# The delta net's gate columns: multiplied beside the second token group, 16 columns at a time, in place of a block of 512-column multiplications

## The chip, the cores and the metric

The kernel runs on one core of one Trainium2 chip. The metric is the device time of one launch in microseconds. TensorE (PE) has two rows in the profile: PE for the multiplications and PEld for the loads of the stationary operand, one load for each multiplication.

## What is computed

The reference is two blocks of two layers each on 512 tokens of width 1024. The change touches only the first block, whose layers (two of them) project the normed input to eleven groups of 512 columns and to 16 narrow columns:

```python
for l in range(DEPTH):                       # DEPTH = 2
    h = rms_norm(x, norm_g[l])
    (gu, gv, gz, rq, rk, rv, rz, dq, dk, dv, dz,
     a_f, b_f, a_b, b_b) = jnp.split(h @ w_in[l], IN_OFFSETS, axis=-1)
    y_a = gmlp_branch(gu, gv, gz, ...)
    y_b = retention_branch(rq, rk, rv, rz, ...)
    y_c = gdn_branch(dq, dk, dv, dz, a_f, b_f, a_b, b_b, ...)
    ...
# in gdn_branch: four heads each way
g_f = -a_rate[0] * jax.nn.softplus(a_f + dtb[0])     # and g_b from a_b
beta_f = jax.nn.sigmoid(b_f)                         # and beta_b from b_b
```

The 16 narrow columns (`a_f b_f a_b b_b`, four each) are the gate columns of the delta net.

## The kernel before

**Operands in halves.** Each float32 operand is kept as a rounded part and a rest (`hh` and `hl` for the activations, `wh` and `wl` for a weight granule, `wab_h` and `wab_l` for the gate columns). A product is three multiplications (`three`, lines 838 to 841): high by high, high by low, low by high. Every one loads its stationary operand, 128x128, and streams up to 512 moving columns into a PSUM bank (`bk[0]` to `bk[7]`).

**Weights** arrive as granules of 128x1024 in four slots. For each granule ScalarE (ACT) rounds it to `wh` (`hi`) and GpSimd (POOL) computes the rest `wl` (`lo`, line 2388, two halves). TensorE waits for `lo_ready` before a granule.

**The start of a layer on TensorE** is written out by hand: 

1. `token_tiles(0)`: the first token group (columns `gv`). The activations are the stationary operand: for each of 8 blocks k of the input width and each of 4 tiles t of 128 tokens, `hh` or `hl` of (k, t) is loaded and 512 weight columns are streamed. The activations are not yet scaled by the norm's root; the copy out of PSUM multiplies each token's row by it (`root[:, 0, t]`). In the middle stand the sums of squares for the norm (`norm_sums`, line 849) and in the next group the four spreads of the root (`norm_row`, line 856).
2. `token_tiles(4)`: the second token group (columns `rv`), 32 pairs (k, t), 96 multiplications.
3. The gate block (lines 945 to 951): for each k one `three` with a 128-column window of `wab_h` or `wab_l` as stationary operand, of which 16 columns are wanted, and the 512 tokens of `hh` and `hl` as moving operand, into bank 5. Here `hh` and `hl` are the normed activations, which ACT (line 1788) and POOL (line 2434) write over the unscaled ones, two k after each granule of the second token group. ACT copies the bank to `ab_rows` (line 1814).
4. Feature tiles 8 to 11 (columns `gu`): weights stationary, 512 tokens moving, 24 multiplications each. After tile 8 four transposes of `ab_rows` (line 957) bring the gate values to tokens by rows in bank 6.
5. Feature tiles 12 onward. After tile 12 come the decay sums (line 964) and after tile 13 `token_mix`, which writes banks 4 to 7.

**VectorE (DVE)** waits for the transposes and computes from them the gates' logarithm arguments (lines 2714 to 2725); ACT takes the exponentials and logarithms behind tile 9 and the granule after it; DVE forms `gdec` for the decay sums.

**POOL** works in this order: `hl` 0, 1, granule 8, `hl` 2, 3, granule 9, `hl` 4, 5, granule 10, `hl` 6, 7, granule 11 (lines 2432 to 2438).

In the rows of the profile `bank<-wh,hh` names the bank, the moving and the stationary operand; `128*128` is the size of the stationary one. In the gate block the moving operand is `hh` or `hl` and the stationary one `wab_h` or `wab_l`.

Of the kernel before, what the change touches and what calls it, by code (L numbers as in the profile page):

```python
# [124 lines left out]
def layer_signals(nc):  # L125
    per = dict(
        x_ready=8, sq_ready=8, sq_added=6, norm_sd=1, norm_rec=1, ht_ready=8, hh_ready=8, hl_ready=8,
        proj_taken=44, wab_hi=1, wab_lo=1, ab_rows=1, ab_done=3, log_args=2, log_done=2,
        g_ready=1, gc_ready=1, norm_spread=2,
        vhat_sd=4, vhat_ready=4, lnvar=4, mix_done=4, y_ready=8, y_gated=8,  # L130
        rope_ready=8,
        lgt_ready=1, back_ready=4, arg_ready=4, mask_ready=4, score_done=16, p_ready=16, o_done=4, o_taken=4,
        gn_var=1, gn_sd=1, gn_ready=4, gn_turned=4,
        conv_ready=12, silu_ready=12, nsq_ready=8, l2_done=8, l2_sd=2, qb_ready=1, delta_arg=1, delta_ready=1,
        kt_done=4, ktok_ready=4, vt_done=4, vtok_ready=4,
        blocks_done=1, blocks_out=2, arg_small=1, exp_small=1, solved=2, gz_ready=4, gz_taken=4,
        rows_done=8, kk_done=4, kq_done=4, ag_ready=8, e_ready=16, lt_ready=8, st_ready=8,
        last_ready=8, qg_ready=8, y0_ready=8, x0_ready=8,
        t_done=8, t_ready=8, u_done=8, inv_ready=12,
        rhs_ready=20, ks_done=24, r_ready=24,  # L140
        vn_done=32, vn_ready=32, s_done=24, s_ready=24, out_done=32, go_sq=4, go_ss=8, go_sd=4, go_rec=4, yc_raw=4,
        z_mul=4,
        yh_ready=12, yl_ready=12, gate_taken=24, merged=24, mh_ready=8, ml_ready=8, xl_ready=8,
        dve_own=DVE_OWN, act_own=ACT_OWN,
    )
    return {k: Signal(nc, k, v) for k, v in per.items()}
# [3 lines left out]
DVE_OWN = 64 + 2 * (SUB - 1)  # L150
# [303 lines left out]
def build(nc, stream, params, consts, consts2, gains, xin, memin, out, n_granules):  # L454
# [72 lines left out]
    ab_rows = sb("ab_rows", [P, T], at=cur[0])  # L527
# [214 lines left out]
    with block:  # L742
# [92 lines left out]
        def _(pe):  # L835
# [27 lines left out]
            with pe.Fori(0, DEPTH) as L:  # L863
# [5 lines left out]
                def inc(ins, sig):  # L869
                    ins.then_inc(s[sig].sem, 1)  # L870
# [22 lines left out]
                def feature_tile(g):  # L893

                    weights(g)
                    taken(g)
                    w = g % SLOTS
                    for k in range(KD):
                        m = three(bk[g % 4], wh[w][:, k * P:(k + 1) * P], wl[w][:, k * P:(k + 1) * P],
                                  hh[:, k], hl[:, k], k == 0, k == KD - 1)  # L900
                    m.then_inc(granule_done, 1)
# [9 lines left out]
                def norm_row():  # L911

                    wait("norm_rec", 1)
                    inc(spread(bk[7], root[:, 0], ident), "norm_spread")

                def token_tiles(g0, between={}):

                    for j in range(4):
# [5 lines left out]
                        for kk, t in order:  # L924
# [10 lines left out]
                            cols = slice(kk * T, (kk + 1) * T)  # L935
                            m = three(bk[t], hh[:, k, t * P:(t + 1) * P], hl[:, k, t * P:(t + 1) * P],
# [8 lines left out]
                wait("wab_lo", 1)  # L945
                wide = [w[:, :, :].rearrange("p a b -> p (a b)") for w in (wab_h, wab_l)]
                for k in range(KD):
                    wait("hl_ready", k + 1)
                    m = three(bk[5], wide[0][:, 16 * k:16 * k + P], wide[1][:, 16 * k:16 * k + P], hh[:, k], hl[:, k],
                              k == 0, k == KD - 1)  # L950
                inc(m, "ab_done")
                for g in range(8, 12):
                    feature_tile(g)
                    if g == 8:
                        wait("ab_rows", 1)
                        for t in range(NT):
                            m = nc.tensor.transpose(bk[6][:, t * P:(t + 1) * P], ab_rows[:, t * P:(t + 1) * P], ident)
                        inc(m, "ab_done")
# [8 lines left out]
                def token_mix():  # L967

                    wait("vhat_ready", 4)
                    wait("gc_ready", 1)  # L970
                    for g in range(4):
# [746 lines left out]
        def _(act):  # L1718
# [42 lines left out]
            with act.Fori(0, DEPTH) as L:  # L1761
# [49 lines left out]
                for g in range(8, 12):  # L1811
                    if g == 8:
                        wait("ab_done", 1)
                        inc(A(ab_rows[:, :], bk[5], ACT.Copy), "ab_rows")
                    act.wait_ge(granule_done, G + g + 1)
                    inc(A(ug[g - 8][:, :], bk[g % 4], ACT.Gelu), "proj_taken")
# [566 lines left out]
        def _(pool):  # L2383
# [24 lines left out]
            with pool.Fori(0, DEPTH) as L:  # L2408
# [23 lines left out]
                for k in range(KD):  # L2432
                    wait("hh_ready", k + 1)
                    inc(TT(hl[:, k], ht[k % 4][:, :], hh[:, k].bitcast(F32), ALU.subtract), "hl_ready")  # L2434
                    if k in (1, 3, 5):
                        lo(8 + k // 2)
# [197 lines left out]
        def _(dve):  # L2634
# [32 lines left out]
            with dve.Fori(0, DEPTH) as L:  # L2667
# [46 lines left out]
                wait("ab_done", 2)  # L2714
                ab = b4[6][:, :, 0:16].rearrange("p t (d x h) -> p t d x h", d=2, x=2)
                g3 = [gtmp[:, i, :].rearrange("p (t d h) -> p t d h", t=NT, d=2) for i in range(3)]
                dh = lambda r: bc(r.rearrange("p (d h) -> p d h", d=2).unsqueeze(1), [P, NT, 2, H])
                flat_beta = beta[:, :, :, :].rearrange("p t d h -> p (t d h)")
                step(V.tensor_scalar(beta[:, :, :, :], ab[:, :, :, 1, :], 0.0, None, ALU.min))
                step(V.tensor_scalar(g3[2], ab[:, :, :, 1, :], 0.0, None, ALU.max))  # L2720
                step(V.tensor_tensor(gtmp[:, 2, :], flat_beta, gtmp[:, 2, :], ALU.subtract))
                for t in range(NT):
                    step(V.tensor_tensor(g3[0][:, t], ab[:, t, :, 0, :], R["dt"].rearrange("p (d h) -> p d h", d=2), ALU.add))
# [9 lines left out]
                wait("ab_done", 3)  # L2733
# [801 lines left out]
```

## Time and profile before

| | |
|---|---|
| median of 3 runs | 2597.67 us (2596.41 to 2597.96) |
| the profiled execution, its own time | 2597.58 us |
| its span | 2595.7 us |
| PE busy | 98% of the span, 12788 multiplications |
| PEld busy | 79% |
| POOL, ACT, DVE busy | 51%, 41%, 40% |
| granted TensorE clock | 0.997 |

The timeline lists instructions with start and length in microseconds. The length of a multiplication runs from its start to its result, so neighbours overlap: 512 columns are shown with 0.39 us while the next one starts 0.23 us later. The pace is read from start to start. The plain float32 multiplications of lines 849 and 964 stand in the trace as two rows each, one for each pass.

### The profile page before, as it was taken

What the parts mean: (1) busy time and instruction counts of PE and PEld (TensorE: products, weight loads), DVE (VectorE), ACT (ScalarE), POOL (GpSimd) and SP (SyncE); (2) the same over time, 40 slices, a digit from 0 to 9 for tenths busy, and PEclk for the clock granted to TensorE, in tenths of its full rate; (3) what the DMA queues carried; (4) which work ended last, traced back from release to release, by engine and by line L of the source; (5) the groups of instructions that cost most, each with busy time, mean ns of one, the idle gap of its engine ahead of it and who ended that gap; (6) DMA issues with size and microseconds to landing.
All of it is one profiled execution on the core that took longest, in us unless ns stands there. A gap on an engine that the chain in (4) does not pass through costs nothing.

```text
span 2595.7 us, 36414 instructions
## 1 busy us (share of the span) xinstructions
PE 2552.3 (98%) x12788; PEld 2049.6 (79%) x12788; DVE 1034.9 (40%) x2185; ACT 1064.1 (41%) x1642; POOL 1328.3 (51%) x1016
## 2 busy tenths in 40 slices
PE   9999999999999999999999999999999989999999
PEld 7878888888778888888876478888887746888887
DVE  6567542114575653114666632111014574211100
ACT  6336453235526453224456433333234463333321
POOL 6424755566533665556742135666456212555553
PEclk9999999999999999999999999999999999999999
DMA  5212113324212212333321113333333101223332
GB/s 193 87 49 82 50 35 97 97 91 132 88 58 66 74 35 72 98 96 115 115 72 33 33 57 90 96 97 97 97 116 112 49 25 57 90 97 97 96 98 73
DMA packets 62366, 215.12 MB, mean 83 GB/s; under 512 B 7312, under 2 KB 10512, under 8 KB 61840
## 3 DMA queue, kind: packets, MB, share of 16 engines
q1 hardware_dynamic: 62224, 213.28, 26.5%
q8 instruction: 83, 1.36, 0.2%
q14 instruction: 59, 0.48, 0.1%
HBM read 211.16 MB, written 2.10 MB: 82 GB/s over the span
## 4 chain that ended last, share of the span: by engine, by line
PE 76%; issue 11%; POOL 8%; DVE 3%; ACT 2%; POOLq 0%; ACTq 0%; DVEq 0%
PE bank L839 19%; PE bank L841 19%; PE bank L840 19%; POOL wl L2388 6%; PE pair L839 2%; PE pair L840 2%; PE pair L841 2%; PE pair L1610 2%; PE bank L1569 1%; PE bank L1570 1%; PE bank L1592 1%; POOL hl L2434 1%; PE pair L1423 1%; PE pair L849 1%; PE bank L1187 1%
## 5 line engine op out<-in xcount | busy, mean ns | idle before, releaser
L2388 POOL TENSOR_TENSOR wl<-raw,wh 128x512 fp32r<-128x512 f32 x766 | 1022.1, 1357 | 1142.5 <-ACT wh L2019 380.7
L839 PE MATMUL bank<-hh,wh 128*128 128x512 f32 x1600 | 632.7, 395 | 0.0
L841 PE MATMUL bank<-hh,wl 128*128 128x512 f32 x1600 | 623.4, 390 | 0.0
L840 PE MATMUL bank<-hl,wh 128*128 128x512 f32 x1600 | 622.9, 389 | 0.0
L841 PEld LDWEIGHTS bank<-hh,wl 128*128 128x128 f32 x1600 | 300.3, 188 | 63.3
L839 PEld LDWEIGHTS bank<-hh,wh 128*128 128x128 f32 x1600 | 300.6, 188 | 60.6 <-issue 0.5
L840 PEld LDWEIGHTS bank<-hl,wh 128*128 128x128 f32 x1600 | 300.7, 188 | 60.1 <-issue 0.5
L2339 ACT CAST wh<-raw 128x1024 fp32r<-128x1024 f32 x120 | 125.7, 1049 | 253.8 <-PE pair L841 140.2
L1780 ACT CAST wh<-raw 128x1024 fp32r<-128x1024 f32 x104 | 109.3, 1052 | 129.7 <-PE bank L841 97.7
L839 PE MATMUL bank<-wh,hh 128*128 128x512 f32 (+2 forms) x352 | 139.5, 396 | 2.9 <-ACT vg L1799 1.6
L2019 ACT CAST wh<-raw 128x1024 fp32r<-128x1024 f32 x84 | 87.0, 1051 | 128.4 <-PE bank L841 109.0
L841 PE MATMUL bank<-wh,hl 128*128 128x512 f32 (+2 forms) x352 | 134.0, 381 | 0.0
L840 PE MATMUL bank<-wl,hh 128*128 128x512 f32 (+2 forms) x352 | 133.6, 380 | 0.0
L2987 DVE TENSOR_TENSOR gs<-gs,bank 128x512 f32<-128x512 f32 x24 | 16.4, 684 | 261.8 <-PE bank L841 261.8
L3361 DVE TENSOR_TENSOR at<-row,bank 128x512 f32<-128x512 f32 x44 | 30.3, 688 | 202.2 <-PE bank L841 199.4
L1968 ACT CAST wh<-raw 128x1024 fp32r<-128x1024 f32 x72 | 75.3, 1046 | 85.0 <-PE pair L841 43.8
L839 PE MATMUL bank<-ah,wh 128*128 (+1 forms) x264 | 102.7, 389 | 0.0
L840 PE MATMUL bank<-al,wh 128*128 (+1 forms) x264 | 102.7, 389 | 0.0
L841 PE MATMUL bank<-ah,wl 128*128 (+1 forms) x264 | 102.7, 389 | 0.0
L1987 ACT ACTIVATE gs<-bank 128x512 f32<-128x512 f32 x48 | 28.8, 600 | 171.0 <-PE bank L841 171.0
L3358 DVE TENSOR_TENSOR at<-row,bank 128x512 f32<-128x512 f32 x44 | 30.3, 688 | 162.7 <-PE bank L841 162.0
L839 PEld LDWEIGHTS bank<-wh,hh 128*128 128x128 f32 x352 | 66.7, 189 | 16.7 <-ACT vg L1799 3.6
(459 smaller groups left out, 4649.6 us busy)
## 6 DMA issues: line engine op xcount, KB each, us to landing
raw<-stream SPq DMA_DIRECT2D x384, 512.0 KB, 3.6
mraw<-memin SPq DMA_DIRECT2D x3, 1024.0 KB, 5.4
par<-params SPq DMA_DIRECT2D x2, 1124.5 KB, 8.9
out<-xT SPq DMA_DIRECT2D x8, 256.0 KB, 2.0
con<-consts SPq DMA_DIRECT2D x1, 1540.0 KB, 14.9
xT<-xin SPq DMA_DIRECT2D x2, 512.0 KB, 4.5
xT<-xin SPq DMA_DIRECT2D x1, 1024.0 KB, 8.4
con<-consts SPq DMA_DIRECT2D x1, 512.0 KB, 3.1
```

Of the source, the lines that this page charges most:

```text
L839: mm(o, ah, bh, start=start, stop=False)
L840: mm(o, ah, bl, start=False, stop=False)
L841: return mm(o, al, bh, start=False, stop=stop)
L1610: x = mm(bk[value_bank(i, phase, a)], vv, pts[a % 2][kb][:, :], start=(kb == 0), stop=(kb == nk - 1))
L1780: nc.scalar.copy(wh[g % SLOTS][:, :], raw[g % SLOTS][:, :]).then_inc(hi_ready, 1)
L1968: nc.scalar.copy(wh[g % SLOTS][:, :], raw[g % SLOTS][:, :]).then_inc(hi_ready, 1)
L1987: A(gs[e][:, :], bk[(e + 1) % 4], ACT.Sigmoid).then_inc(s["gate_taken"].sem, 1)
L2019: nc.scalar.copy(wh[g % SLOTS][:, :], raw[g % SLOTS][:, :]).then_inc(hi_ready, 1)
L2339: nc.scalar.copy(wh[slot][:, :], raw[slot][:, :]).then_inc(hi_ready, 1)
L2388: m = TT(wl[slot][:, c], raw[slot][:, c], wh[slot][:, c].bitcast(F32), ALU.subtract)
L3358: V.tensor_tensor(at_[j][:, :], row[:, :], bk[2 * j], ALU.mult).then_inc(t["f_gate"].sem, 1)
L3361: V.tensor_tensor(at_[j][:, :], row[:, :], bk[2 * j + 1], ALU.mult).then_inc(t["f_up"].sem, 1)
```

## The change

The 16 gate columns are computed inside the second token group. There `hh` (or `hl`) of (k, t) is the stationary operand anyway; the new helper `gate_columns` puts three multiplications with 16 moving columns ahead of the three with 512, into 16 columns for each t of bank 5. The instruction for each multiplication still names its own load. The gate block, the copy to `ab_rows` and the four transposes are gone. The values come out with tokens as rows and without the norm's root, so DVE multiplies by it: 12 small instructions in place of 6. Feature tile 8, which now follows the token group at once, waits for `hl` itself and writes bank 4 in place of bank 0, so that it does not wait for the copies of the `rv` tiles out of banks 0 to 3. POOL computes granule 10's rest behind `hl` 7 instead of behind `hl` 5.

```diff
-                def feature_tile(g):
+                def feature_tile(g, b=None):
                     weights(g)
-                    taken(g)
+                    if b is None:
+                        taken(g)
                     w = g % SLOTS
                     for k in range(KD):
-                        m = three(bk[g % 4], wh[w][:, k * P:(k + 1) * P], wl[w][:, k * P:(k + 1) * P],
+                        if g == 8:
+                            wait("hl_ready", k + 1)
+                        m = three(bk[g % 4 if b is None else b], wh[w][:, k * P:(k + 1) * P], wl[w][:, k * P:(k + 1) * P],
                                   hh[:, k], hl[:, k], k == 0, k == KD - 1)
...
+                def gate_columns(k, t):
+                    if (k, t) == (0, 0):
+                        wait("wab_lo", 1)
+                    o, cols, ts = bk[5][:, 16 * t:16 * t + 16], slice(16 * k, 16 * k + 16), slice(t * P, (t + 1) * P)
+                    mm(o, hh[:, k, ts], wab_h[:, 0, cols], start=(k == 0 and t == 0), stop=False, skip_group_check=True)
+                    mm(o, hh[:, k, ts], wab_l[:, 0, cols], start=False, stop=False, skip_group_check=True)
+                    m = mm(o, hl[:, k, ts], wab_h[:, 0, cols], start=False, stop=(k == KD - 1), skip_group_check=True)
+                    if (k, t) == (KD - 1, NT - 1):
+                        inc(m, "ab_done")
...
+                            if g0 == 4:
+                                gate_columns(k, t)
                             m = three(bk[t], hh[:, k, t * P:(t + 1) * P], hl[:, k, t * P:(t + 1) * P],
...
-                wait("wab_lo", 1)
-                wide = [w[:, :, :].rearrange("p a b -> p (a b)") for w in (wab_h, wab_l)]
-                for k in range(KD):
-                    wait("hl_ready", k + 1)
-                    m = three(bk[5], wide[0][:, 16 * k:16 * k + P], wide[1][:, 16 * k:16 * k + P], hh[:, k], hl[:, k],
-                              k == 0, k == KD - 1)
-                inc(m, "ab_done")
-                for g in range(8, 12):
+                feature_tile(8, 4)
+                for g in range(9, 12):
                     feature_tile(g)
-                    if g == 8:
-                        wait("ab_rows", 1)
-                        for t in range(NT):
-                            m = nc.tensor.transpose(bk[6][:, t * P:(t + 1) * P], ab_rows[:, t * P:(t + 1) * P], ident)
-                        inc(m, "ab_done")
...
-                    if g == 8:
-                        wait("ab_done", 1)
-                        inc(A(ab_rows[:, :], bk[5], ACT.Copy), "ab_rows")
...
-                    if k in (1, 3, 5):
-                        lo(8 + k // 2)
+                    if k in (1, 3, 7):
+                        lo(8 + min(k, 5) // 2)
...
-                step(V.tensor_scalar(beta[:, :, :, :], ab[:, :, :, 1, :], 0.0, None, ALU.min))
-                step(V.tensor_scalar(g3[2], ab[:, :, :, 1, :], 0.0, None, ALU.max))
+                for t in range(NT):
+                    r = root[:, 0, t:t + 1]
+                    step(V.tensor_scalar(beta[:, t], ab[:, t, :, 1, :], r, 0.0, ALU.mult, ALU.min))
+                    step(V.tensor_scalar(g3[2][:, t], ab[:, t, :, 1, :], r, 0.0, ALU.mult, ALU.max))
+                    step(V.scalar_tensor_tensor(g3[0][:, t], ab[:, t, :, 0, :], r, R["dt"].rearrange("p (d h) -> p d h", d=2),
+                                                ALU.mult, ALU.add))
                 step(V.tensor_tensor(gtmp[:, 2, :], flat_beta, gtmp[:, 2, :], ALU.subtract))
...
```

`token_mix` also gets a wait for the copy of tile 8 out of bank 4 (`proj_taken` 9).

Three places in the order of the instructions follow. In the kernel after, `three` stands one line higher (838 to 840), and lines 923 to 925 are those of `gate_columns`. First, TensorE at the start of the second token group, before; `wh_56` and `wl_60` are slot 0's weight halves, the moving operand.

```order
L867 ISA [waits lo_ready]
L839 MATMUL bank<-wh_56,hh 128x512 [waits proj_taken]
L840 MATMUL bank<-wl_60,hh 128x512
L841 MATMUL bank<-wh_56,hl 128x512
L867 REGISTER_ALU
```

The same place on TensorE after:

```order
L866 ISA [waits lo_ready]
L866 REGISTER_ALU [waits proj_taken]
L923 MATMUL bank<-wab_h,hh 128x16 [waits wab_lo]
L924 MATMUL bank<-wab_l,hh 128x16
L925 MATMUL bank<-wab_h,hl 128x16
L838 MATMUL bank<-wh_56,hh 128x512
L839 MATMUL bank<-wl_60,hh 128x512
L840 MATMUL bank<-wh_56,hl 128x512
```

Three multiplications of 16 columns now stand ahead of each three of 512, at all 32 pairs (k, t).

Second, TensorE between the second token group and feature tile 8, before, where the gate block stands; `wh_59` is slot 3, the token group's last granule.

```order
L839 MATMUL bank<-wh_59,hh 128x512
L840 MATMUL bank<-wl_63,hh 128x512
L841 MATMUL bank<-wh_59,hl 128x512
L839 MATMUL bank<-hh,wab_h 128x512 [waits hl_ready,wab_lo]
L840 MATMUL bank<-hl,wab_h 128x512
L841 MATMUL bank<-hh,wab_l 128x512
L839 MATMUL bank<-hh,wab_h 128x512 [waits hl_ready]
```

The same place on TensorE after:

```order
L838 MATMUL bank<-wh_59,hh 128x512
L839 MATMUL bank<-wl_63,hh 128x512
L840 MATMUL bank<-wh_59,hl 128x512
L872 REGISTER_ALU
L838 MATMUL bank<-hh,wh_56 128x512 [waits hl_ready,lo_ready]
L839 MATMUL bank<-hl,wh_56 128x512
L840 MATMUL bank<-hh,wl_60 128x512
L838 MATMUL bank<-hh,wh_56 128x512 [waits hl_ready]
```

The gate block's 24 rows are gone, and the waits for `hl` stand at feature tile 8.

Third, POOL from `hl` 5 on, before (`wl_62` is granule 10's rest; POOL's lines stand two higher in the kernel after):

```order
L2434 TENSOR_TENSOR hl<-ht_85,hh 128x512 [waits hh_ready]
L2423 REGISTER_ALU [waits hl_ready]
L2388 TENSOR_TENSOR wl_62<-raw_54,wh_58 128x512 [waits hi_ready]
L2388 TENSOR_TENSOR wl_62<-raw_54,wh_58 128x512
L2412 REGISTER_ALU
L2434 TENSOR_TENSOR hl<-ht_86,hh 128x512 [waits hh_ready]
L2412 REGISTER_ALU [waits hl_ready]
L2434 TENSOR_TENSOR hl<-ht_87,hh 128x512 [waits hh_ready]
```

The same place on POOL after:

```order
L2436 TENSOR_TENSOR hl<-ht_85,hh 128x512 [waits hh_ready]
L2414 REGISTER_ALU [waits hl_ready]
L2436 TENSOR_TENSOR hl<-ht_86,hh 128x512 [waits hh_ready]
L2414 REGISTER_ALU [waits hl_ready]
L2436 TENSOR_TENSOR hl<-ht_87,hh 128x512 [waits hh_ready]
L2425 REGISTER_ALU [waits hl_ready]
L2390 TENSOR_TENSOR wl_62<-raw_54,wh_58 128x512 [waits hi_ready]
L2390 TENSOR_TENSOR wl_62<-raw_54,wh_58 128x512
```

Granule 10's two halves now stand behind `hl` 7.

## Rows read from the trace of the kernel before

**Rows 1.** The page: busy time, share of the span and instructions.

```profile
PE 2552.3 (98%) x12788; PEld 2049.6 (79%) x12788; DVE 1034.9 (40%) x2185; ACT 1064.1 (41%) x1642; POOL 1328.3 (51%) x1016
```

**Rows 2.** Timeline of PE, gate block of layer 1: start us, us, instruction [idle before <-releaser].

```profile
59.65 0.39 PE L839 MATMUL bank<-hh,wab_h 128*128 128x512 f32 x1
...
65.96 0.50 PE L839 MATMUL bank<-hh,wab_h 128*128 128x512 f32 x1 [0.71 <-POOL hl L2434]
...
66.76 0.39 PE L839 MATMUL bank<-hh,wh 128*128 128x512 f32 x1
```

**Rows 3.** Timeline of PE, end of feature tile 8, the transposes, tile 9.

```profile
71.98 0.40 PE L841 MATMUL bank<-hh,wl 128*128 128x512 f32 x1
72.22 0.60 PE L957 MATMUL pair<-con,ab_rows 128*128 128x128 f32 x4
...
72.89 0.40 PE L840 MATMUL bank<-hl,wh 128*128 128x512 f32 x1
...
75.43 0.39 PE L839 MATMUL bank<-hh,wh 128*128 128x512 f32 x1
```

**Rows 4.** Timeline, layer 1's sums of squares: 16 narrow multiplications between 512-column ones.

```profile
27.32 0.39 PE L841 MATMUL bank<-wh,hl 128*128 128x512 f32 x1
27.32 1.08 PEld L849 LDWEIGHTS pair<-con,ssum 128*128 128x128 f32 x8
...
28.33 0.97 PEld L849 LDWEIGHTS pair<-con,sq 128*128 128x128 f32 x8
...
29.22 0.19 PEld L839 LDWEIGHTS bank<-wh,hh 128*128 128x128 f32 x1
...
29.57 0.40 PE L840 MATMUL bank<-wl,hh 128*128 128x512 f32 x1
```

**Rows 5.** Timeline around the decay sums: four passes with 16 moving columns.

```profile
94.24 0.39 PE L841 MATMUL bank<-hh,wl 128*128 128x512 f32 x1
94.47 0.51 PE L964 MATMUL pair<-gdec,con 128*128 128x16 f32 x4
...
95.15 0.40 PE L840 MATMUL bank<-hl,wh 128*128 128x512 f32 x1
```

**Rows 6.** Second token group's start: PE's tenth multiplication; the first two loads.

```profile
39.37 0.43 PE L839 MATMUL bank<-wh,hh 128*128 128x512 f32 x1
...
37.13 0.19 PEld L839 LDWEIGHTS bank<-wh,hh 128*128 128x128 f32 x1 [1.20 <-ACT vg L1799]
37.24 0.19 PEld L840 LDWEIGHTS bank<-wl,hh 128*128 128x128 f32 x1
```

**Rows 7.** Groups of PEld, shapes apart: total us, mean ns; | idle before.

```profile
L840 PEld LDWEIGHTS bank<-wl,hh 128*128 128x128 f32 x352 | 66.8, 190 | 11.1 <-issue 0.2
L839 PEld LDWEIGHTS bank<-wh,hh 128*128 128x128 f32 x352 | 66.7, 189 | 16.7 <-ACT vg L1799 3.6 <-issue 2.4
```

**Rows 8.** Timeline of ACT and POOL behind the second token group.

```profile
59.85 0.62 ACT L1788 CAST hh<-ht 128x512 fp32r<-128x512 f32 x1 [2.94 <-PE bank L841]
...
59.55 3.25 POOL L2388 TENSOR_TENSOR wl<-raw,wh 128x512 fp32r<-128x512 f32 x2 [0.16 <-POOL hl L2434]
62.76 1.46 POOL L2434 TENSOR_TENSOR hl<-ht,hh 128x512 fp32r<-128x512 f32 x1
64.38 1.52 POOL L2434 TENSOR_TENSOR hl<-ht,hh 128x512 fp32r<-128x512 f32 x1 [0.16 <-POOL hl L2434]
```

**Rows 9.** Timeline of DVE and ACT: the gate arithmetic and who needs it.

```profile
73.53 0.77 DVE L2723 TENSOR_TENSOR gtmp<-pair,par 128x8 f32<-128x8 f32 x4
...
80.05 1.28 ACT L1820 ACT_TABLE_LOAD   x1
```

**Rows 10.** Timeline of PE, layer 2's gate block, first row and the row behind it.

```profile
672.27 0.39 PE L839 MATMUL bank<-hh,wab_h 128*128 128x512 f32 x1
...
679.40 0.40 PE L839 MATMUL bank<-hh,wh 128*128 128x512 f32 x1
```

**Rows 11.** Busy time in a stretch with many narrow multiplications; granted clock behind POOL.

```profile
200.00:220.00 20.00, 20.00 (x224) 16.81 (x223) 10.01 (x12) 16.04 (x20) 8.46 (x6) 1.00 0.28 80
```

More of the change, by code:

```diff
@@ L127, in layer_signals @@
         x_ready=8, sq_ready=8, sq_added=6, norm_sd=1, norm_rec=1, ht_ready=8, hh_ready=8, hl_ready=8,
-        proj_taken=44, wab_hi=1, wab_lo=1, ab_rows=1, ab_done=3, log_args=2, log_done=2,
+        proj_taken=44, wab_hi=1, wab_lo=1, ab_done=2, log_args=2, log_done=2,
         g_ready=1, gc_ready=1, norm_spread=2,
@@ L146, in layer_signals @@
     return {k: Signal(nc, k, v) for k, v in per.items()}
-DVE_OWN = 64 + 2 * (SUB - 1)
+DVE_OWN = 70 + 2 * (SUB - 1)
 ELIMINATED = (range(0, 3), range(3, 9), range(9, 15), range(15, SUB - 1))
@@ L526, in build @@
     rv = [sb(f"rv{i}", [P, T]) for i in range(4)]
-    ab_rows = sb("ab_rows", [P, T], at=cur[0])
     qraw = [sb(f"qraw{i}", [P, T]) for i in range(4)]
@@ L970, in token_mix @@
                     wait("gc_ready", 1)
+                    wait("proj_taken", 9)
                     for g in range(4):
@@ L1811, in _ @@
                 for g in range(8, 12):
-                    if g == 8:
-                        wait("ab_done", 1)
-                        inc(A(ab_rows[:, :], bk[5], ACT.Copy), "ab_rows")
                     act.wait_ge(granule_done, G + g + 1)
-                    inc(A(ug[g - 8][:, :], bk[g % 4], ACT.Gelu), "proj_taken")
+                    inc(A(ug[g - 8][:, :], bk[4 if g == 8 else g % 4], ACT.Gelu), "proj_taken")
                     hi(g + 4)
@@ L2712, in _ @@
                 inc(V.tensor_tensor(lgt[:, 1, :], lgt[:, 0, :], dl, ALU.min), "log_args")
-                wait("ab_done", 2)
-                ab = b4[6][:, :, 0:16].rearrange("p t (d x h) -> p t d x h", d=2, x=2)
+                wait("ab_done", 1)
+                ab = bk[5][:, 0:64].rearrange("p (t d x h) -> p t d x h", t=NT, d=2, x=2)
                 g3 = [gtmp[:, i, :].rearrange("p (t d h) -> p t d h", t=NT, d=2) for i in range(3)]
-                dh = lambda r: bc(r.rearrange("p (d h) -> p d h", d=2).unsqueeze(1), [P, NT, 2, H])
                 flat_beta = beta[:, :, :, :].rearrange("p t d h -> p (t d h)")
-                step(V.tensor_scalar(beta[:, :, :, :], ab[:, :, :, 1, :], 0.0, None, ALU.min))
-                step(V.tensor_scalar(g3[2], ab[:, :, :, 1, :], 0.0, None, ALU.max))
+                for t in range(NT):
[4 more added lines that the diff above has]
+                                                ALU.mult, ALU.add))
                 step(V.tensor_tensor(gtmp[:, 2, :], flat_beta, gtmp[:, 2, :], ALU.subtract))
-                for t in range(NT):
-                    step(V.tensor_tensor(g3[0][:, t], ab[:, t, :, 0, :], R["dt"].rearrange("p (d h) -> p d h", d=2), ALU.add))
                 step(V.tensor_scalar(gtmp[:, 1, :], gtmp[:, 0, :], -1.0, None, ALU.mult))
@@ L2732, in _ @@
                     inc(o, "g_ready") if t == NT - 1 else step(o)
-                wait("ab_done", 3)
+                wait("ab_done", 2)
                 inc(V.tensor_copy(gc[:, :, :, :].rearrange("p d t h -> p (d t h)"), bk[6][:, 64:96]), "gc_ready")
```

## The prediction

> **What bounds the kernel now.** I read the page first: PE is busy for 98% of the span, the others for about half of it or less [rows 1]. So nearly every microsecond that TensorE's sequence gains or loses counts, and a microsecond on another engine counts only where TensorE waits for it. Next came the timeline of TensorE around the code that changes, read from start to start. The third step was the timelines of ACT, POOL and DVE there, for what TensorE will wait for when its own order changes.
>
> The plain pace is that of feature tile 8: its first multiplication starts at 66.76 [rows 2], its 24th at 71.98 [rows 3]. That is 5.22 / 23 = 0.227 us for one of 512 columns, its load included. The load costs nothing there: it takes place while the multiplication ahead streams. What a load costs that has no such cover is seen twice. Where TensorE comes out of a wait, the first load starts at 37.13 and the second at 37.24 [rows 6]: the second can start only when the first set of weights is taken over, 0.11 later. And in a row of narrow multiplications (one moving column each) the eighth load follows the first by the same step: loads start at 28.33 and, eight on, at 29.22, so 0.89 / 8 = 0.111 us each [rows 4]. A narrow multiplication thus costs its load, not its columns. This decides the case, because the change replaces wide multiplications by four times as many narrow ones.
>
> **What is removed, for each layer.** The gate block runs from 59.65 to 66.76, 7.11 us [rows 2]; in layer 2 from 672.27 to 679.40, 7.13 [rows 10]. At the plain pace its 24 multiplications would take 5.4; the rest is mostly waiting for POOL's `hl` 6 and 7, the last of which held TensorE idle for 0.71 before 65.96 [rows 2]. All of the 7.11 goes, if that wait doesn't come back at feature tile 8 (below). The four transposes: from 71.98 to 75.43 there are 13 steps between 512-column multiplications, 13 x 0.227 = 2.95, and it took 3.45, so 0.50 goes with the transposes [rows 3]. Third, at the start of the token group TensorE follows ACT's copies of the `vg` tiles out of the banks: nine multiplications take 37.13 to 39.37, 2.24 us [rows 6], where 9 x 0.233 (the slightly slower pace after a gap: 72.89 to 75.43 is 2.54 for 11 [rows 3], 0.231) gives 2.10. With the narrow ones between, TensorE comes to each bank later than ACT frees it, and 0.14 goes. Sum: 7.11 + 0.50 + 0.14 = 7.75 us.
>
> **What is added.** 32 pairs (k, t) with three narrow multiplications each, 96 in a layer, all on TensorE and with nothing but TensorE behind them. In a group of three narrow and three wide, the first narrow one's load lies under the wide one ahead. The second's and third's, and the first wide one's, are bare: each can begin only when the one ahead has taken over its weights. That is three bare loads for each group, 32 x 3 = 96 in all, the same number as narrow multiplications. Their price from the nearest rows:
> - 16 in a row: from the wide one at 27.32 to the second wide one at 29.57 is 2.25; less two steps of 0.227 it is 1.80, or 0.112 each [rows 4].
> - 4 in a row, with 16 moving columns just as here: from 94.24 to 95.15 is 0.91; less 0.454 it is 0.456, or 0.114 each [rows 5]. Columns 1 or 16 make no difference that shows.
> - 4 transposes, 71.98 to 72.89: again 0.456 [rows 3], and 0.50 if the slower steps behind them are counted.
> So three in a row cost 0.456 - 0.111 = 0.345, and with one more slow step 0.35. I take that, since rows 5 have the same moving width: 32 x 0.35 = 11.2 us. The low end is 96 x 0.111 = 10.7. The high end takes the transposes' 0.50 / 4 = 0.125, 96 x 0.125 = 12.0. The rows are of plain float32 and the new ones of the rounded kind, but the load at 37.13 is of that kind and took the same 0.11 [rows 6].
>
> A load isn't spared because its operand is already in the array. In the token groups two successive multiplications have the same `hh` of (k, t), and both lines have a load for each of their 352, 189 and 190 ns [rows 7].
>
> **What moves.** Feature tile 8 now follows the token group and waits for `hl` k by k. TensorE leaves the token group at 37.13 + 22.5 (59.65 less 37.13) + 11.2 - 0.14 = 70.7. The last two `hh` need the last granule of the group, as before: then ACT begins 0.2 behind TensorE (59.85) and needs 0.62, a step of 0.16 and 0.62 more; POOL's `hl` takes 1.46 and 1.52 with 0.16 between [rows 8]. Before, POOL was still busy for 3.25 from 59.55 with granule 10 and then came to `hl` 6 at 62.76 [rows 8]; in the new order that work stands behind. So `hl` 6 is there at 70.7 + 0.2 + 0.62 + 0.1 + 1.46 = 73.1 and `hl` 7 at 74.8. Tile 8 needs them after 18 and 21 multiplications, at 74.8 and 75.5. The margins are 1.7 and 0.7 us, so I cost this at nothing. Earlier `hl` wait for earlier granules of the group, each now 2.8 us longer, and are not late. Granule 10's rest is ready about 3 us behind `hl` 7, near 78, and tile 10 starts near 81.6; granule 11's follows near 81 and tile 11 starts near 87. Tile 8 in bank 4 waits for no copy.
>
> DVE's gate arithmetic has six more instructions of about 0.19 (0.77 for four [rows 9]), 1.2 us, but it starts at 70.7 in place of 72.85 on a sequence that is later by some 3.5; it ends long before ACT's table load behind granule 13 (80.05 before [rows 9], some 3.5 later after). ACT loses one copy of 0.60 for which nobody is short. No DMA is added.
>
> **The sum.** For each layer + 11.2 - 7.75 = + 3.45 us, twice + 6.9 us. Against the profiled execution's own 2597.58 (span 2595.7 and 1.9 around it) that is **2604.5 us**; the median of the runs, 2597.67, is 0.09 higher, which is nothing here. With the ends: 10.7 gives 5.9 and 12.0 gives 8.5, so 2603.4 to 2606.1. Later phases are fed by TensorE itself and shift with it.
>
> A page speaks against this size. The profile's rows give 0.111 us for each narrow multiplication with its load. The Trainium skill (TensorE: Matmul & The Clock Gate, Back-to-back issue gap) states some 81 ns sustained for a load and a multiplication at 128 columns. By it the 96 would take an estimated 7.8 us and the sum would be about zero; the traces here never show such a pace.
>
> **Rivals.**
> - **Repeated operand not loaded again.** Then only the load of `hl` and that of the first wide one are bare, 2 x 0.111 and a little, 0.24 for a group: 32 x 0.24 = 7.7, nothing gained or lost, 2597.5. The load rows speak against it [rows 7]. A partial overlap of bare loads would end in the same place. 0.10 for both.
> - **Loads run ahead by several (faster).** Between two wide ones 0.227 - 0.111 = 0.116 is free on the load side, in three wide ones 0.35, just enough for three more loads. If weights could be queued, a narrow one would cost its 16 columns alone, estimated at 0.02 from 0.227 for 512 and a small step: 96 x 0.02 = 1.9, less 7.75, twice: - 11.7, 2585.9. It decides from a bare load of under 0.08. Against it: no load in rows 4 and 6 starts before its forerunner is taken over. 0.04.
> - **The wait for `hl` comes back at tile 8.** If `hl` 7 is as late behind the token group as before, 65.96 - 59.65 = 6.3, and tile 8 needs it at 4.8, TensorE waits 1.5 in each layer: + 3.0, 2607.5. Against it: POOL's 3.25 is out of the way. 0.08.
> - **Narrow ones cost more than a load**, each a whole step of 0.227, or the granted clock falls in the token group (at half the clock its 96 wide ones alone would take 0.227 more each): 96 x 0.227 = 21.8, + 14 for each layer, 2625.7. A stretch with 224 mostly narrow multiplications in 20 us was granted 1.00 [rows 11]. 0.03.
>
> **Chances.** Forecast 0.75, rivals 0.10, 0.04, 0.08 and 0.03. The range 2601.5 to 2608.0 holds the forecast with both ends, the late `hl` and the edge of a partial overlap, over 8 in 10. A measurement of this kernel tells some 0.2%, 5.2 us, from no change; the forecast's low end is 5.9. Slower by over 0.2% 0.82, within it 0.14, faster 0.04.
>
> **What would show it.** In the profile after, loads of `hh` and `hl` for the 16-column multiplications with starts 0.11 apart, and a step of 1.03 us for each three narrow and three wide; a token group of some 33.6 us in place of 22.5; feature tile 8 right behind it without idle time from POOL; no row for transposes. The forecast is wrong if the group's step is near 0.9 (loads overlap or are spared) or if PE's row at tile 8 shows idle time before `hl`.

## The result, and the profile after

The kernel after takes 2604.22 us (median of 11 runs, 2602.76 to 2605.51), the kernel before 2597.14 (11 runs, 2594.87 to 2597.96): the ratio is 1.0029, with a 95% interval of 1.0021 to 1.0036, so + 7.1 us, from + 5.5 to + 9.3. It was forecast as + 6.9. In all 11 executions the mean granted clock was 0.996 to 0.998. The profiled execution has a span of 2602.0 us.

From the page of the kernel after: busy time and number of instructions, which answers to [rows 1].

```profile
PE 2561.0 (98%) x12924; PEld 2061.7 (79%) x12924; DVE 1024.1 (39%) x2197; ACT 1061.3 (41%) x1640; POOL 1326.5 (51%) x1016
```

136 more multiplications: 192 narrow ones in, 48 wide ones and 8 transposes out. The timeline of PE in the second token group of layer 1 (start, length):

```profile
36.96 0.27 PE L923 MATMUL bank<-wab_h,hh 128*128 128x16 f32 x1 [0.85 <-ACT vg L1804]
...
50.68 0.40 PE L840 MATMUL bank<-wh,hl 128*128 128x512 f32 x1
50.91 0.17 PE L923 MATMUL bank<-wab_h,hh 128*128 128x16 f32 x1
50.94 0.26 PE L924 MATMUL bank<-wab_l,hh 128*128 128x16 f32 x1
51.05 0.26 PE L925 MATMUL bank<-wab_h,hl 128*128 128x16 f32 x1
51.16 0.48 PE L838 MATMUL bank<-wh,hh 128*128 128x512 f32 x1
51.48 0.39 PE L839 MATMUL bank<-wl,hh 128*128 128x512 f32 x1
51.71 0.40 PE L840 MATMUL bank<-wh,hl 128*128 128x512 f32 x1
51.94 0.17 PE L923 MATMUL bank<-wab_h,hh 128*128 128x16 f32 x1
```

From 50.91 to 51.94 is one step: 1.03 us for three narrow and three wide. The loads of the same step:

```profile
50.68 0.19 PEld L923 LDWEIGHTS bank<-wab_h,hh 128*128 128x128 f32 x1
50.92 0.19 PEld L924 LDWEIGHTS bank<-wab_l,hh 128*128 128x128 f32 x1
51.02 0.19 PEld L925 LDWEIGHTS bank<-wab_h,hl 128*128 128x128 f32 x1
51.13 0.19 PEld L838 LDWEIGHTS bank<-wh,hh 128*128 128x128 f32 x1
51.25 0.19 PEld L839 LDWEIGHTS bank<-wl,hh 128*128 128x128 f32 x1
51.48 0.19 PEld L840 LDWEIGHTS bank<-wh,hl 128*128 128x128 f32 x1
```

The load of the first narrow one starts at 50.68 together with the wide one ahead and lies under it. Then the starts of the loads follow each other by 0.10 to 0.12 (50.92, 51.02, 51.13, 51.25), each behind a narrow multiplication; behind a wide one the step is 0.23 again. The loads at 50.92, 51.02 and 51.13 are the bare ones. The recorded starts of the narrow multiplications (50.91 and then 50.94) hide this. That it is the loads that set the pace is put to the test below.

The end of the group and the end of feature tile 8, which answers to [rows 2] and [rows 3], and POOL there, which answers to [rows 8]:

```profile
70.24 0.40 PE L840 MATMUL bank<-wh,hl 128*128 128x512 f32 x1
70.48 0.39 PE L838 MATMUL bank<-hh,wh 128*128 128x512 f32 x1
...
75.94 0.39 PE L838 MATMUL bank<-hh,wh 128*128 128x512 f32 x1
...
71.37 1.29 POOL L2436 TENSOR_TENSOR hl<-ht,hh 128x512 fp32r<-128x512 f32 x1 [4.86 <-ACT hh L1793]
72.83 1.29 POOL L2436 TENSOR_TENSOR hl<-ht,hh 128x512 fp32r<-128x512 f32 x1 [0.16 <-POOL hl L2436]
```

The group takes 36.96 to 70.48, 33.5 us in place of 22.5; tile 8 follows at once, and `hl` 7 is there at 72.83 + 1.29 = 74.1, 1.1 us before TensorE comes to the tile's 22nd multiplication, which needs it. Tile 8 has no idle time ahead of any row.

One pair of rows gives the whole balance of a layer. ACT's copies of `vg` start just ahead of the token group, which waits for the first of them; the decay sums stand behind everything that the change touches. Each of these rows lists one line's instructions: shortest, median, longest in ns, then the start of the first and of the last in us. First of the kernel before, then of the kernel after:

```profile
L964 PE MATMUL pair<-gdec,con x8: 177/262/263, 94.5 to 707.3; 128*128 128x16 f32 x8
L1799 ACT ACTIVATE vg<-bank,root x8: 687/690/691, 36.4 to 651.2; 128x512 f32<-128x512 f32 x8
```

```profile
L968 PE MATMUL pair<-gdec,con x8: 177/263/263, 97.7 to 713.6; 128*128 128x16 f32 x8
L1804 ACT ACTIVATE vg<-bank,root x8: 687/687/688, 36.1 to 654.0; 128x512 f32<-128x512 f32 x8
```

From the first starts, layer 1 takes 58.1 us before (94.5 less 36.4) and 61.6 after: + 3.5. From the last starts, which are those of layer 2, it is 56.1 and 59.6: + 3.5 again. Below, this is called the stretch of a layer. It leaves out the scatter of the rest of the kernel, and so it tells smaller differences than the time does.

### The profile page after: what moved, and what is told of

Its sections match the earlier page's. It is cut to its first block, busy times and chain, and to the rows that moved or that the text cites. A ratio compares the mean times of both kernels' runs of the same rounds, so it can differ in the third digit from the quotient of the medians.

```text
span 2602.0 us, 36706 instructions
## 1 busy us (share of the span) xinstructions
PE 2561.0 (98%) x12924; PEld 2061.7 (79%) x12924; DVE 1024.1 (39%) x2197; ACT 1061.3 (41%) x1640; POOL 1326.5 (51%) x1016
## 4 chain that ended last, share of the span: by engine, by line
PE 79%; issue 10%; POOL 7%; DVE 3%; ACT 1%; POOLq 0%; ACTq 0%; DVEq 0%
PE bank L838 20%; PE bank L840 20%; PE bank L839 20%; POOL wl L2390 6%; PE pair L838 2%; PE pair L839 2%; PE pair L840 2%; PE pair L1615 2%; PE bank L1574 1%; PE bank L1575 1%; PE bank L1597 1%; PE pair L1428 1%; PE pair L848 1%; PE bank L1192 1%; DVE soft L3321 1%
## 5 line engine op out<-in xcount | busy, mean ns | idle before, releaser
L840 PEld LDWEIGHTS bank<-wh,hl 128*128 128x128 f32 x352 | 66.6, 189 | 12.6
```

The source lines that it names most:

```text
L840: return mm(o, al, bh, start=False, stop=stop)
```

## The experiments

One theory of the price stood against four rivals, and there was one question on what moved. The theory, **loads**: a narrow multiplication costs one load of its stationary operand that nothing covers, whatever it multiplies. Its rivals: the moving columns count; a load of what is already there can be spared; the cost lies in changing between streams; a fixed cost for each instruction. The edits are shown shortened: `...` and words in place of arguments stand for what is left out. Times are medians; the kernel before, on the same chip at the same time, took 2596.55 for the first four and 2596.92 for the next four.

**More moving columns.**

```diff
-                    o, cols, ts = bk[5][:, 16 * t:16 * t + 16], ...
-                    mm(o, hh[:, k, ts], wab_h[:, 0, cols], ...)
+                    o, ts = bk[5][:, P * t:P * t + P], slice(t * P, (t + 1) * P)
+                    mm(o, hh[:, k, ts], wide[0], ...)      # 128 columns from 16k on; DVE reads the first 16
```

> The kernel after, with 128 moving columns in each narrow multiplication in place of 16 (a window of which 16 columns are wanted), the rest unchanged. Theory (each narrow one costs a bare load of its stationary operand, 0.111 us, and its columns lie under that): 128 columns stream in about 0.057 us (a quarter of 0.227), less than 0.111, so nothing changes: 7 us above the kernel before, near 2604. Rival (the moving columns cost too): 112 more columns at 0.227 / 512 us each are 0.050, 192 times, + 9.5 us: near 2614.

Measured: 2603.87 us, ratio 1.0027 (1.0017 to 1.0036). The step between two groups in its timeline of PE:

```profile
50.19 0.23 PE L924 MATMUL bank<-wab_h,hh 128*128 128x128 f32 x1
...
51.22 0.23 PE L924 MATMUL bank<-wab_h,hh 128*128 128x128 f32 x1
```

Still 1.03 us with eight times the columns. That the columns count, up to these 128, is out.

**Another order in the group.**

```diff
-                                gate_columns(k, t)
-                            m = three(...)
+                                gate_columns(k, t, 0); mm(bk[t], hh of (k, t), wh, ...)
+                                gate_columns(k, t, 1); mm(bk[t], hh of (k, t), wl, ...)
+                                gate_columns(k, t, 2); m = mm(bk[t], hl of (k, t), wh, ...)
```

> The kernel after, with the order in each group changed: each narrow multiplication stands directly ahead of the wide one with the same stationary operand, narrow, wide, narrow, wide, narrow, wide, in place of three and three. Theory (a load is bare behind a narrow one and covered behind a wide one, whatever its operand): still three bare loads in a group, so the step stays near 1.03 us and the time 7 us above the kernel before, near 2604. Rival 1 (a load of what is already in the array is spared when neighbours share it): the three bare loads go, 192 x 0.111 = 21 us less than the kernel after, near 2583. Rival 2 (a change between narrow and wide costs by itself): slower than the kernel after, by 0.02 us for each of the 128 more changes in a layer or so, some 5 us.

Measured: 2604.09 us, ratio 1.0028 (1.0018 to 1.0038). Its loads:

```profile
50.52 0.19 PEld L952 LDWEIGHTS bank<-wh,hh 128*128 128x128 f32 x1
50.63 0.19 PEld L924 LDWEIGHTS bank<-wab_l,hh 128*128 128x128 f32 x1
50.87 0.19 PEld L954 LDWEIGHTS bank<-wl,hh 128*128 128x128 f32 x1
50.98 0.19 PEld L924 LDWEIGHTS bank<-wab_h,hl 128*128 128x128 f32 x1
```

The steps are 0.11, 0.24, 0.11. The load at 50.52 follows a narrow multiplication with the very same `hh`, and its step is the full 0.11 all the same. So nothing is spared for a repeated operand, though four neighbours share it, and six changes between narrow and wide in a group cost what two do. Both rivals are out.

**Twice the narrow ones.**

```diff
+                    mm(o2, hh[:, k, t2_], wab_h[:, 0, cols], ...)     # o2: bk[5] from column 64 on
+                    mm(o2, hh[:, k, t2_], wab_l[:, 0, cols], ...)
+                    mm(o2, hl[:, k, t2_], wab_h[:, 0, cols], ...)
```

> The kernel after, with each group's three narrow multiplications done twice (the second set into unused columns of the same bank). Theory: three more bare loads in a group, 192 x 0.111 = 21.3 us more than the kernel after, near 2625.5, and a step of 1.36 us in place of 1.03. Rival (the cost is one of changing between two streams, not one for each load): little more than the kernel after, under 2610.

Measured: six executions, and they fall apart: 2623.38, 2624.64 and 2626.0, and 2660.28, 2660.77 and 2660.99. The ratio over all, 1.0192 (1.0142 to 1.0241), mixes two kinds and says little. The lower three are 28.1 us above the kernel before at their middle and so 21.0 above the kernel after, where 21.3 was forecast; the profile of such a one has a step of 1.35 (50.06 to 51.41), and the stretch of layer 1 is 72.3 us, 10.7 more than after. The upper three have a mean granted clock of 0.983 in place of 0.998 to 0.999; what that is the last two experiments show.

**A quarter of the load.**

```diff
+                    o2, t2_ = bk[5][0:32, 64 + 16 * t:80 + 16 * t], slice(t * P, t * P + 32)
+                    ...                                               # the three of above with 32 tokens
```

> The kernel after, with three more narrow multiplications ahead of each group's three, whose stationary operand has 32 columns in place of 128 (a quarter of the tokens; into unused columns of the same bank). Theory (the cost is the load, and a load's time goes with the stationary columns, 0.11 / 4 = 0.028 us for 32): of the three more loads the first takes the covered place behind the wide one, two are bare with 0.028 each, and the old first one, 0.111, is now bare too: 0.167 x 64 = 10.7 us more than the kernel after, near 2615. Rival (a fixed cost of 0.11 for each multiplication with its load, whatever its size): as in the run with full doubling, 21.3 us more, near 2625.5.

Measured: 2615.02 us, ratio 1.0071 (1.0058 to 1.0084): 18.5 us above the kernel before and so 11.4 above the kernel after (7.1); forecast 10.7. The loads:

```profile
50.50 0.11 PEld L925 LDWEIGHTS bank<-wab_l,hh 128*32 128x32 f32 x1
50.53 0.11 PEld L926 LDWEIGHTS bank<-wab_h,hl 128*32 128x32 f32 x1
50.56 0.19 PEld L927 LDWEIGHTS bank<-wab_h,hh 128*128 128x128 f32 x1
50.67 0.19 PEld L928 LDWEIGHTS bank<-wab_l,hh 128*128 128x128 f32 x1
```

A load of 32 columns takes a step of 0.03, one of 128 columns 0.11. A fixed cost for each instruction is out: the price goes with the stationary columns. The Trainium skill (TensorE: Matmul & The Clock Gate, LDWEIGHTS) gives the time of a load as its columns over 1.2 GHz, which is an estimated 0.027 us for 32 columns and 0.107 for 128; the trace agrees, with 0.03 and 0.11, at the full clock. At the lower level of the clock it does not: the last experiment shows 0.21 us for 128 columns.

**One load less.** Both halves of the gate columns stand side by side, 32 moving columns, and DVE adds the results.

```diff
-                    mm(o, hh[:, k, ts], wab_h[:, 0, cols], ...)
-                    mm(o, hh[:, k, ts], wab_l[:, 0, cols], ...)
-                    m = mm(o, hl[:, k, ts], wab_h[:, 0, cols], ...)
+                    mm(o, hh[:, k, ts], both, ...)
+                    m = mm(o, hl[:, k, ts], both, ...)
```

> The kernel after, with the gate columns' two halves side by side, 32 moving columns: hh by both and hl by both, two narrow multiplications in a group in place of three; DVE adds the two results (two more small instructions). Theory (the cost goes with the number of bare loads): one bare load less in each of 64 groups, 64 x 0.111 to 0.115 = 7.1 to 7.4 us less than the kernel after, so level with the kernel before, 2597. Rival (a cost for each group, not for each load): as the kernel after, 2604.

Measured: 2596.8 us, ratio 1.0000 (0.9990 to 1.0009). One bare load fewer in each group gives back all of the 7 us, and a cost for each group in place of each load is out too. With this form the change would have been neutral.

**POOL's old order in the kernel after.**

```diff
-                    if k in (1, 3, 7):
-                        lo(8 + min(k, 5) // 2)
+                    if k in (1, 3, 5):
+                        lo(8 + k // 2)
```

> The kernel after, with POOL's old order: granule 10's rest behind hl 5 again, ahead of hl 6 and 7. Theory (from the trace of the kernel after: POOL stands idle for 4.86 us before hl 6, in which 2.7 us of granule 10 fit): no change, near 2604. Rival, as the prediction has it (the order is what takes the wait for hl away): hl 7 is late again by some 1.5 us in each layer, 3.0 us more, near 2607.

Measured: 2604.1 us, ratio 1.0028 (1.0018 to 1.0037), the same as the kernel after. Its POOL:

```profile
67.46 2.53 POOL L2390 TENSOR_TENSOR wl<-raw,wh 128x512 fp32r<-128x512 f32 x2 [0.16 <-POOL hl L2436]
72.16 1.29 POOL L2436 TENSOR_TENSOR hl<-ht,hh 128x512 fp32r<-128x512 f32 x1 [2.17 <-ACT hh L1793]
```

Granule 10 is done at 70.0, and POOL then still waits 2.17 us for ACT. The longer token group alone has taken the wait for `hl` away; POOL's order has no part in it.

**POOL's new order in the kernel before** (the same two lines the other way round).

> The kernel before, with POOL's new order alone. Theory (the gate block of the kernel before waits 1.5 us in each layer because POOL has 3.25 us of granule 10 in front of hl 6 and 7): hl 7 is ready near 63.5 in place of 65.9, and tile 8 starts 1.5 us earlier in each layer: 3.0 us less than the kernel before, near 2594. Rival (ACT's hh 6 and 7 or granules 10 and 11 are late next): no gain.

Measured: 2594.16 us, ratio 0.9989 (0.9980 to 0.9998), 2.8 us less (0.5 to 5.2). The stretches of the layers are 1.5 us shorter each, 56.6 and 54.6 us. In its timeline the gate block runs from 58.74 to 64.33, 5.59 us in place of the 7.11 of [rows 2], with no idle time in it:

```profile
58.74 0.39 PE L839 MATMUL bank<-hh,wab_h 128*128 128x512 f32 x1
...
64.33 0.39 PE L839 MATMUL bank<-hh,wh 128*128 128x512 f32 x1
```
There, where the token group is short, the order is worth what was worked out.

**A packed gate block.** The block stays, with the halves side by side in the stationary window, and POOL's new order.

```diff
-                    m = three(bk[5], wide[0][:, 16 * k:16 * k + P], wide[1][:, 16 * k:16 * k + P], hh[:, k], hl[:, k],
-                              k == 0, k == KD - 1)
+                    mm(bk[5], wide[:, 32 * k:32 * k + P], hh[:, k], start=(k == 0), stop=False)
+                    m = mm(bk[5], wide[:, 32 * k:32 * k + P], hl[:, k], start=False, stop=(k == KD - 1))
```

> The kernel before, with POOL's new order and with both halves of the gate columns side by side in one 128-column stationary window (16 columns of the high half, 16 of the low): two wide multiplications for each k, hh and hl, in place of three, so 16 in the block in place of 24; DVE adds the two results. Theory (wide multiplications cost 0.23 each and the block is long enough to meet POOL only in part): 8 x 0.23 = 1.85 less in each layer, 1.5 less by the order, and 0.7 given back because the shorter block reaches hl 7 before it is there: 5.3 us less than the kernel before, near 2592. Rival (hl 7 sets the start of tile 8 whatever the block's length): as with POOL's order alone, near 2594.

Measured: 2591.79 us, ratio 0.9980 (0.9971 to 0.9989), 5.1 us less. The wait that was forecast is there, smaller than the 0.7 us that was worked out: 63.58 less 62.88 less a step of 0.23 is 0.47 us.

```profile
62.88 0.40 PE L951 MATMUL bank<-hl,wab 128*128 128x512 f32 x1
63.58 0.50 PE L950 MATMUL bank<-hh,wab 128*128 128x512 f32 x1 [0.30 <-POOL hl L2439]
```

The stretch of each layer is 55.3 and 53.3 us (91.9 less 36.6, 702.1 less 648.8), 2.8 less than before:

```profile
L965 PE MATMUL pair<-gdec,con x8: 177/262/263, 91.9 to 702.1; 128*128 128x16 f32 x8
L1802 ACT ACTIVATE vg<-bank,root x8: 687/689/690, 36.6 to 648.8; 128x512 f32<-128x512 f32 x8
```

**Tile 8 ahead of the packed block.**

```diff
+                feature_tile(8, 4)
                 wait("wab_lo", 1)
                 ...                      # the packed block, without waits for hl
-                for g in range(8, 12):
+                for g in range(9, 12):   # the transposes behind tile 9
```

> The kernel of the packed block (two wide multiplications for each k, POOL's new order), with feature tile 8 in bank 4 ahead of the gate block and the transposes behind tile 9, so that the block finds all of hl ready. Theory: the wait of 0.47 us that is left in the packed block (63.58 less 62.88 less one step of 0.23) goes in each layer, 0.9 us: near 6 us less than the kernel before, 2591. Rival (ACT's exponentials, which come behind the gate arithmetic, are now late and hold up the copies of tiles 10 and 11): as the packed block or slower, 2592 or more.

Measured: 2589.76 us against 2597.45, ratio 0.9970 (0.9958 to 0.9981), 7.7 us less than the kernel before. It beats both kernels. The forecast 6 lies within the interval (4.9 less to 10.9 less), but this interval overlaps that of the packed block, 2.9 to 7.5 less, so the two times don't tell what tile 8's place is worth. The stretches do: 54.6 us in layer 1 (90.7 less 36.1) and 52.7 in layer 2, so 3.5 and 3.4 less than before, and 0.7 and 0.6 less than with the packed block alone. By the profiles tile 8 ahead of the block gives 1.3 us, where 0.9 was forecast:

```profile
L968 PE MATMUL pair<-gdec,con x8: 177/263/263, 90.7 to 700.3; 128*128 128x16 f32 x8
L1806 ACT ACTIVATE vg<-bank,root x8: 687/688/689, 36.1 to 647.6; 128x512 f32<-128x512 f32 x8
```

**Three times the narrow ones, and twice once more, for the clock.** The first adds three more of the same lines, `o3` from column 128 on; the second is the kernel with twice the narrow ones, unchanged.

> The kernel after, with nine narrow multiplications in each group in place of three (the further six into unused columns of the same bank). With six, the time was 2623.4 to 2626.0 in three executions and 2660.3 to 2661.0 in three at a mean granted clock of 0.983. Theory 1 (loads alone): 384 more bare loads at 0.111, 42.6 us more than the kernel after, near 2647, at a mean clock near 0.998. Theory 2 (the granted clock falls to its lower level where TensorE's wide multiplications stand too thin): 2647 plus 40 us or more, in each execution, and the profile shows a granted clock under 1 in the two token groups.

> The kernel with six narrow multiplications in each group once more, for a profile of the longer case. Theory: either 2624 at a mean clock of 0.998, or 2660 at 0.983; in the latter the profile shows the lower level of the clock, 1.2 GHz, inside the token groups (24 to 30 us of it in each layer, in which a wide multiplication takes 0.43 us in place of 0.23) and the plain clock elsewhere. Rival: the 37 us lie in some later phase.

Measured: with nine narrow ones in each group 2692.04 and 2696.07 us, ratio 1.0372 (1.0353 to 1.0391), mean granted clock of the profiled one 0.978. With six once more 2624.55 and 2663.86, and the profile caught the longer kind, with a clock of 0.983. Busy time by stretches of that execution; the columns are the stretch in us, its length, then PE, PEld, DVE, ACT and POOL busy, the granted clock, the DMA share and GB/s:

```profile
60.00:66.00 6.00, 6.00 (x42) 5.38 (x40) 2.63 (x5) 2.28 (x3) 4.49 (x4) 1.00 0.00 0
...
666.00:667.00 1.00, 1.00 (x8) 1.00 (x7) 0.84 (x4) 0.97 (x2) 0.00 (x0) 0.72 0.00 0
667.00:668.00 1.00, 1.00 (x3) 0.80 (x3) 0.84 (x4) 0.98 (x2) 0.31 (x1) 0.50 0.00 0
...
747.00:748.00 1.00, 1.00 (x4) 0.78 (x3) 0.89 (x4) 0.97 (x2) 0.95 (x1) 0.50 0.00 0
748.00:750.00 2.00, 2.00 (x10) 1.60 (x9) 1.38 (x3) 1.90 (x4) 1.73 (x2) 0.91 0.00 0
```

In layer 1 the clock stays at its full level, 2.4 GHz (the stretch from 60 stands for the whole group). In layer 2 it falls to 1.2 GHz inside the second step of the token group, near 666.4, and comes back 82 us later, in feature tile 8. What TensorE did before it fell: wide multiplications without a gap, then the 0.85 us wait for ACT at the group's start, then 2 us of the group. At the lower level the step is 2.56 us in place of 1.35 (the wide multiplications after narrow ones at 666.66 and 669.22), and the bare loads take 0.21 each (668.09, 668.30, 668.51) in place of 0.11:

```profile
664.50 0.27 PE L924 MATMUL bank<-wab_h,hh 128*128 128x16 f32 x1 [0.85 <-ACT vg L1808]
...
666.66 0.78 PE L838 MATMUL bank<-wh,hh 128*128 128x512 f32 x1
667.24 0.63 PE L839 MATMUL bank<-wl,hh 128*128 128x512 f32 x1
667.66 0.63 PE L840 MATMUL bank<-wh,hl 128*128 128x512 f32 x1
668.09 0.33 PEld L925 LDWEIGHTS bank<-wab_l,hh 128*128 128x128 f32 x1
668.30 0.33 PEld L926 LDWEIGHTS bank<-wab_h,hl 128*128 128x128 f32 x1
668.51 0.33 PEld L927 LDWEIGHTS bank<-wab_h,hh 128*128 128x128 f32 x1
...
669.22 0.77 PE L838 MATMUL bank<-wh,hh 128*128 128x512 f32 x1
...
745.74 0.63 PE L838 MATMUL bank<-hh,wh 128*128 128x512 f32 x1
...
748.30 0.43 PE L838 MATMUL bank<-hh,wh 128*128 128x512 f32 x1
```

The stretch of layer 2 is 108.7 us here and 70.4 in the profiled execution of the shorter kind, 38.3 more; that of layer 1 is 72.3 in both. The two kinds of execution lie 36.0 us apart in the first six (means 2660.7 and 2624.7) and 39.3 in the last two, so the lower clock in layer 2 accounts for the difference. With nine narrow ones the same happens in layer 2: the granted clock is 0.50 in the four stretches of 20 us from 680 to 760, and full again from 790 on, while it is 1.00 throughout the group of layer 1. There the stretch is 82.9 us, 10.6 more than with six, which is again the price of three bare loads in each of 32 groups; the time is 47 us above the 2647 of the loads alone. So of the expectation for the repeat, the lower clock inside the token group was right and "24 to 30 us of it in each layer" was wrong: it is one layer, for nearly the whole group. Why layer 2 and not layer 1, which has the same instructions behind the same wait, and why only some executions with six narrow ones, no run here tells. Nor was it tried whether the clock would fall without the wait at the group's start.

## Why the prediction was right

- **The price of a narrow multiplication**, 0.35 us for three from [rows 4] and [rows 5]: the step is 1.03 us, of which three wide ones at 0.227 are 0.68, so 0.35. Five experiments hold it up: it doesn't change with the moving columns up to 128, with the order or with a repeated operand, it goes with the number of narrow multiplications both ways (three more, one less), and it falls with the stationary columns. Rows of plain float32 priced the rounded kind correctly. Against the rival of the repeated operand the prediction had only [rows 7], loads that lie under wide multiplications; the experiment with the other order shows such a load bare.
- **What is removed**: the group's length, 33.5 against 33.6 forecast, and the balance of a layer, + 3.5 against + 3.45. The 0.14 booked for the start of the group was partly misread. The 2.24 us for nine multiplications hold the bare load that opens the group, 0.11 (37.13 to 37.24), and that is still there: the first step after takes 1.14 us (36.96 to 38.10) and the next 1.03. What the waits behind ACT's `vg` copies gave back is 0.09 at most. The slip is far below what the time can show.
- **The wait for `hl` at tile 8**: cost at nothing, and nothing it was, with 1.1 us to spare for `hl` 7 where 0.7 was worked out (POOL took 1.29 for each, not 1.46 and 1.52). But the prediction put the credit wrongly. It said that POOL's 3.25 us of granule 10 stand behind in the new order, and held that up against the rival of a late `hl`. The kernel with the old order is as fast (2604.1). The longer group leaves POOL idle for 4.86 us, in which granule 10's 2.53 us fit. The error cost nothing here, but in the kernel before the same order is worth 2.8 us, and the prediction didn't see that the change buried a gain of its own: the wait of 1.5 us that its sum books as removed could be had without the narrow multiplications.
- **The 81 ns of the Trainium skill** (TensorE: Matmul & The Clock Gate, Back-to-back issue gap) for a load with its multiplication at 128 columns: by it the time would have been level with the kernel before. The traces differ: at the full clock each bare load of 128 columns takes 0.10 to 0.12 us in every row shown here, with 128 moving columns too, and the kernel after is 7.1 us slower. The measurement decides.
- **The lower clock**, given 0.03 together with dearer narrow ones, did not come with three narrow ones in a group (0.996 to 0.998 in all 11 executions). It was nearer than the evidence quoted against it said. Of the 224 multiplications of [rows 11] 72 are wide, and at 0.227 us each they fill 16.3 of the 20 us, with most of the narrow ones together in the stretch from 208 to 212; it is not a stretch like the new token group. With six narrow ones in a group, the clock fell in four of eight executions. That it holds with three is what the runs show, and not what the prediction had worked out.

## What to carry to other kernels

Price a multiplication of few columns by the load of its stationary operand: the load is free only behind a wide multiplication, and a stationary operand that is "there anyway" is loaded again for each instruction that names it. So count instructions, not columns: put what shares a stationary operand side by side in one multiplication, or keep the narrow matrix stationary and stream 512 columns. And before a block is dissolved because TensorE waits in it, look at what stands in front of the awaited work on its own engine; here two lines of order on POOL gave 2.8 us, where dissolving the block cost 7.1.

## What had not been expected of the hardware

- The granted clock can fall to 1.2 GHz while the profile shows PE busy without a gap: 666 to 748 us with six narrow multiplications to three wide ones, in four of eight executions, and in layer 2 of the profiled one alone. The last gap before was the 0.85 us wait at the group's start. The clock did not come back within the group; it was back 2.6 us after feature tile 8, wide multiplications alone, had begun (745.74 to 748.30).
- At the lower level a bare load takes 0.21 us, about twice the 0.11 of the full level, just as the step of a wide multiplication goes from 0.23 to 0.42 (667.24 to 667.66).
- A wide multiplication right behind a narrow one is recorded with 0.48 us in place of 0.39, and its recorded start (51.16) is 0.32 ahead of that of the next one (51.48), though the pace of wide ones is 0.23. Pace is better read from the starts of the loads, or from one multiplication to the same one a step later.
